# Twelve-line change to ScalarE's table loads in a two-block transformer kernel

### Which function is being tuned?

```python
y = xf * lax.rsqrt(jnp.mean(xf * xf, axis=-1, keepdims=True) + EPS)   # rmsnorm: first block 3x, second block 2x per layer
t * lax.rsqrt(jnp.sum(t * t, axis=-1, keepdims=True) + EPS)           # l2norm of the delta rule's q and k
tc * lax.rsqrt(jnp.mean(tc * tc, axis=-1, keepdims=True) + EPS) * g   # layer norm of the mLSTM's heads
bcum = jnp.cumsum(jax.nn.log_sigmoid(f_pre), axis=-1)                 # mLSTM gates
gate_a, gate_b = jnp.split(jax.nn.sigmoid(merge), 2, axis=-1)         # output gates
a_qkv = jax.nn.silu(centred_conv(a_qkv, gdn_conv_w.astype(jnp.float32)))
```

### Which lines change?

It adds requests for table sets to ScalarE's program: the set with logarithm and exponential ahead of each norm, the mLSTM gates and both head norms; Sigmoid's set after the delta rule's head norm and at the branch gates; SiLU's set at the start. Nothing else is altered.

```diff
+        LN_EXP = "natural_log_exp_and_others"
+
         def setup_act(act):
+            act.preload_act_table(ACT.Silu)
             for k in range(3):
                 act.wait_ge(cols_done, k + 1)
...
         def norm_act(act, own, k):
+            act.preload_act_table_set(LN_EXP)
             for c in range(KC):
                 square_act(act, k, c)
             rstd_act(act, own, k)
...
         def residual_act(act, q, g0, it, gate, norm=None):
 
+            if norm is not None:
+                act.preload_act_table_set(LN_EXP)
             for c in range(KC):
...
         def ml_gates_act(act, own, between):
+            act.preload_act_table_set(LN_EXP)
             for d in range(2):
                 t_ = ml_row(d, 3)
                 act.wait_ge(ml_abs, d + 1)
...
         def ml_post_act(act, own):
+            act.preload_act_table_set(LN_EXP)
             act.wait_ge(var_ready, 1)
...
         def gdn_post_act(act, own):
+            act.preload_act_table_set(LN_EXP)
             act.wait_ge(var_ready, 2)
             var = LNS[:, 0:32]
             own(act.activation(var, var, ACT.Ln, scale=1.0 / HD, bias=EPSC[:, 0:1]))
             act.activation(var, var, ACT.Exp, scale=-0.5).then_inc(var_rstd, 1)
+            act.preload_act_table(ACT.Sigmoid)
...
-            act.preload_act_table_set("natural_log_exp_and_others")
+            act.preload_act_table_set(LN_EXP)
...
         def branch_act(act, L):
+            act.preload_act_table(ACT.Sigmoid)
             act.wait_ge(proj_taken, L * L_GROUPS + (LG + GL["branch"]))
```

### What did one profiled run look like?

One profiled execution on the slowest core, in us unless ns is written; L12 is line 12 of the kernel. 1 busy time (PEld: TensorE's weight loads), 2 busy tenths in 40 slices (PEclk: granted clock), 3 DMA queues, 4 the chain that ended last, 5 costly groups with the idle time before them and its releaser, 6 DMA issues.

```text
span 3503.9 us, 31632 instructions
## 1 busy us (share of the span) xinstructions
PE 3172.6 (91%) x12207; PEld 1686.3 (48%) x12207; DVE 1128.2 (32%) x1879; ACT 648.0 (18%) x1152; POOL 189.5 (5%) x228
## 2 busy tenths in 40 slices
PE   5999665679959999969999999999999999999998
PEld 3444345434447877833354444444433544444444
DVE  3345475675731111122331223330023312233300
ACT  2222412100111111122131111110131311111100
POOL 0000011310001111120000000000000000000000
PEclk7989877889969999979999999999999999999999
DMA  6200000585639999950211212221202112122211
GB/s 214 72 24 25 0 1 1 195 322 184 261 118 328 348 357 353 354 194 25 72 48 48 72 48 93 75 72 66 79 25 72 48 48 72 48 90 78 72 66 42
DMA packets 232672, 412.85 MB, mean 118 GB/s; under 512 B 8177, under 2 KB 137757, under 8 KB 232429
## 3 DMA queue, kind: packets, MB, share of 16 engines
q1 hardware_dynamic: 204800, 314.59, 25.9%
q0 software_dynamic: 27232, 95.51, 7.4%
q10 hardware_dynamic: 525, 1.19, 0.1%
HBM read 386.08 MB, written 25.19 MB: 117 GB/s over the span
## 4 chain that ended last, share of the span: by engine, by line
PE 84%; DMA 6%; DVE 4%; issue 3%; ACT 2%; SPq 0%; POOL 0%; ACTq 0%; POOLq 0%; DVEq 0%
PE PSALL L433 51%; PE PSALL L2184 9%; PE PSALL L1537 6%; PE PSALL L1545 3%; DMA AR<-idx_rows 2%; DMA W<-in_w_branch_b 1%; PE PSALL L403 1%; DMA AR<-hn_rows,AR 1%; PE PSALL L1796 1%; PE PSALL L1092 1%; PE PSALL L701 1%; PE PSALL L720 1%; PE PSALL L333 1%; DVE TMP L412 1%; PE PSALL L2029 1%
## 5 line engine op out<-in xcount | busy, mean ns | idle before, releaser
L433 PE MATMUL PSALL<-HN,W 128*128 128x512 f32 x2880 | 1289.5, 605 | 48.0 <-DMA W<-in_w_branch_b 31.3
L433 PEld LDWEIGHTS PSALL<-HN,W 128*128 128x128 f32 x2880 | 545.2, 193 | 748.2 <-issue 715.1
L433 PE MATMUL PSALL<-AR,W 128*128 128x512 f32 (+1 forms) x784 | 345.9, 598 | 8.8 <-issue 4.2
L2184 PE MATMUL PSALL<-AR,W 128*128 128x512 f32 x704 | 302.5, 592 | 0.0
L1537 PE MATMUL PSALL<-AR,W 128*128 128x128 f32 x2560 | 292.0, 276 | 7.8 <-DVE AR L1578 7.7
L1537 PEld LDWEIGHTS PSALL<-AR,W 128*128 128x128 f32 x2560 | 288.7, 193 | 11.3 <-issue 11.2
L433 PEld LDWEIGHTS PSALL<-AR,W 128*128 128x128 f32 (+1 forms) x784 | 147.1, 189 | 197.0 <-issue 190.4
L2184 PEld LDWEIGHTS PSALL<-AR,W 128*128 128x128 f32 x704 | 133.8, 190 | 168.4 <-issue 168.4
L2162 DVE TENSOR_SCALAR AR<-AR,VEC 128x512 f32<-128x512 f32 x88 | 42.8, 487 | 390.6 <-ACT AR L2142 390.6
L516 DVE TENSOR_TENSOR H<-H,TMP 128x512 f32<-128x512 f32 x40 | 27.7, 693 | 411.1 <-ACT TMP L501 411.1
L2142 ACT ACTIVATE AR<-PSALL 128x512 f32<-128x512 f32 x88 | 52.6, 598 | 533.7 <-PE PSALL L433 533.7
(11 more groups left out here) (442 smaller groups left out, 2739.2 us busy)
## 6 DMA issues: line engine op xcount, KB each, us to landing
W<-in_w_up SPq DMA_DIRECT2D x84, 1024.0 KB
W<-in_w_in SPq DMA_DIRECT2D x26, 2048.0 KB
AR<-in_w_ada POOLq DMA_DIRECT2D x24, 2048.0 KB, 8.3
W<-in_w_gate SPq DMA_DIRECT2D x40, 1024.0 KB
W<-in_w_down SPq DMA_DIRECT2D x40, 1024.0 KB
y_rows<-AR SPq DMA_DIRECT2D x40, 512.0 KB, 10.5
AR<-in_ada_w POOLq DMA_DIRECT2D x8, 2048.0 KB, 8.5
W<-in_w_down SPq DMA_DIRECT2D x8, 2048.0 KB
```

The costliest lines, as they stand in the source:

```text
L433: mm = pe.matmul(o, l, r, start=(i == 0), stop=(i == len(products) - 1))
L2184: mm = pe.matmul(PS[g % 4][:, :], w[:, k - k0, m * P:(m + 1) * P], FF[:, k, :], start=(k == 0), stop=(k == FT - 1))
```

### What were the times without the change?

| quantity | value |
|---|---|
| median of 3 runs | 3499.82 us (3492.76 to 3502.48) |
| profiled execution, its time and its span | 3505.63 us, 3503.9 us |
| TensorE busy | 3172.6 us (91% of the span) |
| ScalarE busy | 648.0 us (18%) |
| chain of work that ended last: TensorE / ScalarE | 84% / 2% |
| one table load on ScalarE | 1283 ns |
| table loads at the norms' Ln (L393) and Exp (L394) | 7 and 7 |
| at the l2 norms' Ln (L866) and Exp (L869) | 4 and 4 |
| at the mLSTM gates' Exp (L638), Ln (L639), Exp (L644) | 2, 2, 1 |
| at the latent norms: by hand (L1897); at their Ln (L1900) and Exp (L1901) | 2; none |

### What was expected?

The prediction took TensorE to carry 84% of the chain of waits, so only loads that leave it standing count; 7.7 + 1.3 + 4.1 + 0.4 = 13.5 us, about 0.4%, gave 3486 us, between 3480 and 3493.

### Faster or slower?

Change in run time: -0.41%.

| | median | spread |
|---|---|---|
| before, timed beside the change | 3497.32 us (10 runs) | 3487.28 to 3508.61 |
| after | 3485.95 us (10 runs) | 3474.66 to 3495.43 |
| ratio after / before | 0.9959 | 95% interval 0.9942 to 0.9975 |

The change makes the kernel faster by about 0.4%. The medians differ by 11.4 us; the ratio stands for 14.3 us (0.0041 x 3497), its interval for 8.7 to 20.3 us. The profiled execution after has a span of 3485.9 us, 18.0 us under that of before.

The account below looks back on a forecast made before the run.

Parts of the forecast that it names:

- mLSTM gates: First block's gates: the load ahead of their last Exp, for which TensorE waits, goes; 1.3 us less.
- Head norm, delta gates, l2 norms: First block's middle: one load less at head norm, one at delta gates, one per l2 pair; 6 x 1.28 = 7.7 us.
- The load ahead of the next pair's Ln: l2 norms: it already runs while TensorE and VectorE work on the current pair; removing it is worth nothing.
- hide behind VectorE's scans or TensorE's projections: mLSTM gates: the loads other than that ahead of the last Exp are covered by this work; no gain counted.
- Norm 0 and the two norms behind the attention: These norms can load the new set while ScalarE idles; 3 x 1.4 = 4.1 us less.
- The other four executions of the norms: Request behind the stream wait, ahead of the first square, costs what it saves; 0.1 us each, 0.4 us gain in all.
- The delta rule's head norm, Sigmoid and SiLU: Their loads end in waits for weights or other work; no gain.

### Why was the prediction right in its sum, and where two of its terms were wrong?

The forecast was 3486 us with a range of 3480 to 3493; 3485.95 us was measured. The main cause is the one it named: the set that holds both functions removes the table load between Ln and Exp where TensorE stands waiting, most of all in the first block's middle. With the two requests of the middle alone (mLSTM gates and head norm) the kernel took 3488.58 us against 3500.87 before, a ratio of 0.9967 (0.9952 to 0.9981), or 11.6 us against the whole change's 14.3 (ratio 0.9959). With the norms' requests alone it took 3500.26 us (0.9998). With every request in its place but asking for a set with only one of the functions it took 3505.55 us (1.0015, interval 1.0000 to 1.0030): at the norms behind the attention, where that load is issued early, it was worth 0.1 us (5.61 to 5.51 us), as another follows it. That the measured median falls within 0.1 us of the forecast is luck: the interval on the gain is 12 us wide, and the errors of the terms below cancel in part.

**Head norm, delta gates, l2 norms: 7.7 us forecast, 8.0 measured.** The head norm fell by 1.29 us and the delta gates by 1.28, one load each. The l2 norms fell from 33.30 to 27.86 us: four loads between Ln and Exp are 5.1 us, and 0.2 us more are shorter sums of the second pair (3.51 to 3.28 us). The load ahead of the next pair's Ln, which the forecast had called worthless, was so: the wait in front of a pair of sums went from 4.19 to 2.91 us, by one load and not by two.

**mLSTM gates: 1.3 us forecast, 2.2 measured.** The forecast took off the load ahead of the last Exp alone; the step that failed is that the other loads "hide behind VectorE's scans or TensorE's projections". One of them sat ahead of the scans. VectorE's first step there had waited 1.35 us for ScalarE's Ln, which had a table load in front of it; with the load gone the chain of scans ended 1.28 us sooner, until TensorE's projections became the last to end, and 0.9 us of it was left; with the 1.28 us of the last Exp's load that is 2.2.

**Norm 0 and the two norms behind the attention: 4.1 us forecast, 1.21 + 1.37 + 1.37 = 4.0 measured.** Right in mechanism and size.

**The other four executions of the norms: 0.4 us of gain forecast, 0.1 us of loss measured.** The forecast had the late request there cost what the dropped load at Exp saves, with 0.1 us left at each norm. Apart from the sums this held: the norm ahead of the router, the one behind the experts and the first norms of layer 0 and layer 1 each came within 0.1 us of the time before. What the forecast left out is TensorE's clock, which moves the time of the 16 sums. At the norm ahead of the router, TensorE was idle for 3.02 us instead of 1.74 before its sums, the granted clock stood at 0.50 for 5.9 us of the sums instead of 3.4, and they took 10.30 us instead of 9.09: the norm lost 1.12 us. At the other three the sums became 0.31, 0.20 and 0.52 us shorter, and the norms gained 0.40, 0.15 and 0.48 us. With the requests of these norms moved ahead of the wait for the stream, the four took 1.1 to 2.8 us less than in the change, 8.5 us together, of which 2.1 us are shorter sums, and the kernel took 3472.25 us (0.9917 of before).

**The delta rule's head norm, Sigmoid and SiLU: nothing forecast, nothing found.** The stretch with the delta rule's head norm, from the issue of the weights that it waits for to the first product with them, took 24.60 us before and 24.63 after. SiLU's load moved from 17.71 to 5.30 us, and VectorE's first product with the conditioning vector began at 17.65 us and not at 19.25, but then it waited for weights until 28.87 us (before 28.16).

The terms thus add up to 14.1 us in the traces where 13.5 were forecast. The 18.0 us between the two profiled spans hold 3.9 us more, in stretches where no request acts (the mLSTM's heads took 175.9 us and not 178.3); the ratio's 14.3 us (8.7 to 20.3) needs none of it.

The Trainium skill's page "ScalarE: Activation LUTs", section "What ACT_TABLE_LOAD costs", charges a change of set with 1283 ns and a drain of about 1380 ns more. The first figure is that of every load here; the second is not seen: an Exp behind a load began 1.30 us after the load had begun (393.10 to 394.40 us), and a norm that lost an exposed load gained 1.37 us. The measurement decides. An estimate by the page's sum of about 2.66 us a switch would have made the forecast about twice what was measured.

### What carries over to other kernels?

Where two functions alternate on a serial chain, first ask for a set that holds both; a load issued early without that brought 0.1 us at the norms behind the attention and nothing to the kernel's time. Then put each request where the engine is idle ahead of a wait, and not behind it: four norms got nothing together until their requests were moved; then 8.5 us came off them, some 6.4 of it without the clock's share in the sums. Judge a removed load by the wait that ends last next to it: of 24 loads, 30.8 us of ScalarE's time, about 14 us reached the end.

### What did the runs show that was not expected?

A load of 1.28 us in front of a burst of matmuls went, at one norm, with nearly as much again through TensorE's clock. At the router's norm TensorE was idle for 3.02 us ahead of the sums in three kernels (the change, the norms' requests alone, and the requests for one function only); the clock then stood at the lower of its two levels for 5.8 to 5.9 us of the sums, which took 10.26 to 10.30 us. In the kernel before, with the requests of the middle alone and with the requests moved it was idle for 1.74 to 1.99 us; the clock was low for 3.4 us and the same 16 matmuls took 9.09 to 9.22 us. That the idle time is the cause is not shown: at the norm behind the experts it grew from 4.62 to 6.09 us and the sums became shorter, 9.63 to 9.32 us. In the l2 norms the first four sums took 1.98 us in the kernel before, at a granted clock of 1.00, and 3.79 us at 0.50 in the kernel whose requests asked for one function only, which has the same loads there, and 3.78 us with the norms' requests alone; differences of 2 us between single traces should be looked up in the granted clock before a cause is given to them.
